# Input projections as seven block products for eight, in a two-block transformer kernel on one core

## Chip, cores, metric

The kernel runs on one core of one Trainium2 chip. The metric is the device time of one execution in microseconds; the median of three runs is taken. All matrices are 32-bit floats.

## What is computed

256 rows of width 1024 pass two transformer blocks. What matters here, in the reference's terms:

```
first block:   x = x + 0.5*ffn1(rms(x));  h = rms(x) @ w_in   (1024 x 4808 + 3072 gates)
               three attentions on slices of h (q, k normed per head), gated, w_out
               x = x + 0.5*ffn2(rms(x))
second block:  x = layer_norm(x)
  2 layers:    h = x @ w_in[l]                                (1024 x 1976)
               MLA and compressed/selected/window attention on slices of h, w_out, layer_norm
               attention over a memory, layer_norm;  conv_ffn, layer_norm
```

## The kernel before

**Panels.** Every weight matrix comes through `ring`, four slots of 2 MB, in panels that are numbered through the program. SyncE loads panel n once `panel_done` has reached n - 3 (`free`, L452); TensorE raises `panel_done` by one at the end of each panel. The mixer's `w_in` is panels 17 to 32: nine of 512 columns, one of 200, six of gates. Each layer begins with four panels of its `w_in`, three of 512 columns and one of 440.

**Seven products for eight.** The gated networks and all down projections already use the Winograd form of Strassen's scheme: activations and weights are cut into 2 x 2 blocks, seven block products replace eight. For that VectorE makes two sums and a difference of each weight panel (`weight_sums`, L1559 to L1574: the results t3, b12 in place, t2), GpSimd makes the fourth (`fourth_sums`, L562 to L574), and VectorE makes sums of the turned activations (`act_sums`). The sums of weights stand in two buffers that alternate with f, the number of the panel among those with sums; so `weight_sums(f)` first waits until panel f - 2 is done:

```
n = FORM_PANELS[f]
if f >= 2:
    dve.wait_ge(panel_done, FORM_PANELS[f - 2] + 1)
```

**Down projection.** `contract` (its products are L795) goes through six panels (4, 4, 4, 4, 4, 2 chunks). The last two are worked together, product by product, in the order LAST; six of the seven products raise `final`, the seventh raises `panel_done` twice, for the fifth panel in the middle and for the sixth at its end. VectorE adds each product to the residual rows as it ends (`gathered`, L1536 and L1534), then does the norm: sums of squares or bn_stats, a wait for ScalarE's reciprocal root (`rstd`, an Ln and an Exp), scaled rows (L1443; in the layers L1463 and L1465). Every engine's instructions run in order, so whatever stands ahead of these additions in VectorE's program holds them up.

**Input projections.** `rows_entry` (L688) transposes tile 0 of the rows (L846; ScalarE copies the result out, L1184), makes its half of the first panel, then does the same with tile 1. `rows_stationary` (L701) makes all further panels: 16 products of 128x128 by 128x512, each of them two instructions in the trace. ScalarE's `evacuate` (L1260) copies them out of PSUM. Ahead of these, ScalarE's order is `rstd` of tile 0, `rstd` of tile 1, then the copies of both tiles' transposes.

**Mixer after the projection.** TensorE's order: gate 0, index heads, gate 1, heads of A, gate 2, four index scores, gate 3, four more, gates 4 and 5, heads of B, heads of C, attention. VectorE norms A's heads (L1789 to L1801), does the index scores with a top-64 selection (L1816 to L1836), then norms B's and C's heads. ScalarE's order follows TensorE's.

**GpSimd.** At the start of each layer it waits for the last down panel, clears three regions (L616, L617, L619) and issues 14 transfers, twelve of which count to `p_in` (the gains of L638 and L639, convolution taps, small weights). TensorE waits for `p_in` after the four panels of `w_in`, ahead of the transposes of the taps; VectorE waits for it ahead of its sums of squares (L1930).

Of the kernel before, what the change touches and what calls it, by code (L numbers as in the profile page):

```python
# [21 lines left out]
ALU = mybir.AluOpType  # L22
# [3 lines left out]
P = 128  # L26
# [48 lines left out]
FIRST_PANELS = [2] * UPS + [1] * DOWNS + [1] * 16 + [1] * 3 + [1] * 2 + [2] * UPS + [1] * DOWNS  # L75
# [35 lines left out]
def turn_bank(b):  # L111
# [3 lines left out]
    if b in (B_N1 + 3, B_N3 + 3):  # L115
        return 3
# [7 lines left out]
def turn_before(b):  # L124
# [4 lines left out]
F_UP1, F_DN1, F_UP2, F_DN2, F_DN = 0, UPS, UPS + DOWNS, 2 * UPS + DOWNS, 2 * (UPS + DOWNS)  # L129
FOURTH_ON_VECTOR = (F_UP1, F_UP1 + 1, F_UP2, F_UP2 + 1)  # L130
FORM_PANELS = list(range(P_UP1, P_UP1 + UPS + DOWNS)) + list(range(P_UP2, P_UP2 + UPS + DOWNS)) + \
    [L_DN + N_LAYER * l + d for l in range(LAYERS) for d in range(DOWNS)]
# [84 lines left out]
def two_blocks_kernel(nc, a, out):  # L217
    ctx = ExitStack()
    with ctx:
# [58 lines left out]
        XS = [w(W_O1 + 512 * k, KD // 2, P) for k in range(3)]  # L278
        slots = w(W_L, 2, 5, 256)
        qk_gain = shared[:, 0:384].rearrange("p (a b) -> p a b", a=6)  # L280
# [98 lines left out]
        ident_in = sem("ident_in")  # L379
# [22 lines left out]

        def quarters(n, chunks, pitch):
# [15 lines left out]
        def stationary(turned_acts, sums, first_tile):  # L419
# [4 lines left out]
            return {1: even[:, :, a1], 2: odd[:, :, a1], 3: sums[2], 4: odd[:, :, a2], 5: sums[0], 6: sums[1], 7: even[:, :, a2]}  # L424
# [14 lines left out]
        def _(sp):  # L439
# [29 lines left out]
            def up(n0, wg, wu):  # L469

                for j in range(UPS):
                    n, c = n0 + j, 256 * j
                    load(n, [(slot(n, KD, 512, 0, 256), wg(c)), (slot(n, KD, 512, 256, 256), wu(c))])
                    if n == 0:
                        bias_inputs()

# [71 lines left out]
        def _(pool):  # L548
# [5 lines left out]
            pool.dma_start(shared[:, 0:384], bass.AP(a["qk_gain"].tensor, 0, [[0, P], [1, 384]])).then_inc(s_in, 16)  # L554
            pool.dma_start(shared[:, 384:640], bass.AP(a["diff_lambda"].tensor, 0, [[0, P], [1, 256]])).then_inc(s_in, 16)
            pool.dma_start(bo_gain, bass.AP(a["diff_out_norm"].tensor, 0, [[0, P], [1, P]])).then_inc(s_in, 16)

            def fourth_sums(fs):

                for f in fs:  # L560
# [3 lines left out]
                    chunks, pitch = 0, 0  # L564
                    for f_up, f_down in ((F_UP1, F_DN1), (F_UP2, F_DN2)):
                        if f_up <= f < f_down:
                            chunks, pitch = KD, 512
                        elif f_down <= f < f_down + DOWNS:
                            chunks, pitch = DOWN[f - f_down], D
                    if f >= F_DN:  # L570
                        chunks, pitch = DOWN[(f - F_DN) % DOWNS], D
# [4 lines left out]
            pool.wait_ge(bias_vec, 1)  # L576
            pool.dma_start(bias_rows, bvec[0:BIAS_HEADS, :]).then_inc(d_out, 16)
# [5 lines left out]
            pool.wait_ge(panel_done, P_WIN)  # L583
# [25 lines left out]
            fourth_sums(range(F_UP2, F_DN))  # L609
            for l in range(LAYERS):  # L610
                if l:
                    pool.wait_ge(panel_done, N_FIRST + N_LAYER * l)
                else:
                    pool.wait_ge(turned, B_MEM + 4)
                    pool.wait_ge(panel_done, N_FIRST)
# [33 lines left out]
                fourth_sums(range(F_DN + DOWNS * l, F_DN + DOWNS * l + DOWNS))  # L649
# [5 lines left out]
        def _(pe):  # L655
# [13 lines left out]
            def weight_stationary(n, g, acts, l=None):  # L669
# [8 lines left out]
                last.then_inc(panel_done, 1)  # L678

            def rows_entry(n, g, width, turn_tile, l=None):  # L680

                n = at(n, N_LAYER, l)
                arrived(n)
                o = group(g, l)
# [1381 lines left out]
```

## Time and profile before

| | |
|---|---|
| median of 3 runs | 1963.92 us (1959.98 to 1966.64) |
| the profiled execution's own time | 1966.44 us |
| its span in the trace | 1964.6 us |
| mean granted TensorE clock | 0.961 |
| TensorE matmul busy | 1855.0 us (94%) |
| VectorE busy | 835.3 us (43%) |
| ScalarE, GpSimd busy | 320.4 us, 152.4 us |
| read from HBM | 262.56 MB, 134 GB/s over the span |

Busy time is the time in which an engine executes. The chain of waits follows the program back from its last instruction, at each step to what released it; what stands on that chain sets the time. In names, psum is the accumulator memory, ring the weight slots, work the large scratch region, x_res the rows, x_t their transpose; SPq and POOLq are the queues from which transfers are issued.

### The profile page before, as it was taken

The numbers are of one execution on the slowest core, as the hardware profiler recorded it, in microseconds if no ns is written. First come the engines' busy times: TensorE is split into PE (matmuls) and PEld (weight loads), VectorE is DVE, ScalarE is ACT, GpSimd is POOL, SyncE is SP. The second block draws the span as 40 slices with busy tenths as digits, with TensorE's granted clock in tenths as the row PEclk, the third lists the DMA queues.
The fourth block names the chain that finished last, engine by engine and source line by source line (L and its number), as shares of the span: only waits on it lengthen the run. The fifth ranks groups of instructions, "written<-read, shape, count | busy, mean of one in ns | idle before, by whom it ended". The sixth has DMA issues, their size and how long they took to land.

```text
span 1964.6 us, 18784 instructions
## 1 busy us (share of the span) xinstructions
PE 1855.0 (94%) x7094; PEld 1253.7 (64%) x7094; DVE 835.3 (43%) x1907; ACT 320.4 (16%) x790; POOL 152.4 (8%) x111
## 2 busy tenths in 40 slices
PE   6999999997899999898999989999899999989997
PEld 5886444543746885446866858884448766678863
DVE  5775400225654776402640125573213620335564
ACT  1111000123501110112520210000023501210000
POOL 1211100000000222300000000001300000000011
PEclk9999999998899999997899999999996999999999
DMA  9644443512054554526014334444443044154540
GB/s 297 198 160 142 170 149 127 189 64 107 1 190 153 169 172 150 197 70 196 1 70 167 129 107 145 156 157 157 143 110 132 1 158 161 45 177 144 170 151 22
DMA packets 162488, 265.39 MB, mean 135 GB/s; under 512 B 4008, under 2 KB 105684, under 8 KB 162270
## 3 DMA queue, kind: packets, MB, share of 16 engines
q1 hardware_dynamic: 157470, 248.18, 37.6%
q0 software_dynamic: 4768, 15.48, 2.4%
q8 instruction: 57, 0.93, 0.2%
q10 hardware_dynamic: 160, 0.52, 0.1%
q14 instruction: 33, 0.27, 0.0%
HBM read 262.56 MB, written 1.08 MB: 134 GB/s over the span
## 4 chain that ended last, share of the span: by engine, by line
PE 90%; ACT 4%; DVE 3%; issue 1%; DMA 1%; DVEq 1%; SPq 0%; ACTq 0%
PE psum L676 21%; PE psum L701 19%; PE psum L739 14%; PE psum L795 13%; PE psum L711 7%; PE psum L913 3%; PE psum L948 3%; PE psum L688 2%; PE psum L846 2%; PE psum L930 2%; PE psum L834 2%; ACT x_t L1184 1%; PE psum L1122 1%; DMA ring<-in_ffn_w_up_dram 1%; ACT work L1184 1%
## 5 line engine op out<-in xcount | busy, mean ns | idle before, releaser
L676 PE MATMUL psum<-x_t,ring 128*128 128x256 f32 x1664 | 365.0, 383 | 4.2 <-ACT x_t L1184 4.2
L676 PEld LDWEIGHTS psum<-x_t,ring 128*128 128x128 f32 x1664 | 319.3, 192 | 49.6 <-ACT x_t L1184 5.4
L701 PE MATMUL psum<-ring,x_t 128*128 128x512 f32 (+2 forms) x672 | 280.6, 579 | 0.0
L701 PEld LDWEIGHTS psum<-ring,x_t 128*128 128x128 f32 x672 | 127.8, 192 | 150.7 <-issue 150.7
L795 PE MATMUL psum<-ring,work 128*128 128x512 f32 x352 | 160.8, 592 | 0.0
L574 POOL TENSOR_TENSOR work<-ring,work 128x1024 f32<-128x1024 f32 (+1 forms) x42 | 102.8, 2447 | 688.8 <-DVE work L1571 688.8
L711 PE MATMUL psum<-ring,x_t 128*128 128x512 f32 x320 | 140.0, 595 | 7.4 <-ACT x_t L1184 7.4
L795 PE MATMUL psum<-work 128*128 128x512 f32 x264 | 122.5, 592 | 0.0
L795 PEld LDWEIGHTS psum<-ring,work 128*128 128x128 f32 x352 | 66.6, 190 | 81.0 <-issue 80.8
L711 PEld LDWEIGHTS psum<-ring,x_t 128*128 128x128 f32 x320 | 60.0, 190 | 81.5 <-issue 71.8
L1687 DVE CUSTOM_DVE_ANT_0 work<-psum,work 128x256 f32<-128x256 f32 (+1 forms) x96 | 31.4, 364 | 174.0 <-PE psum L913 173.8
L2015 DVE TENSOR_SCALAR work<-psum,work 128x256 f32<-128x256 f32 x88 | 47.3, 538 | 127.9 <-PE psum L676 127.9
L913 PE MATMUL psum<-work 128*128 128x256 f32 (+2 forms) x416 | 96.2, 370 | 4.9 <-ACT work L1398 2.2
L1567 DVE TENSOR_TENSOR work<-ring 128x1024 f32<-128x1024 f32 (+1 forms) x46 | 54.0, 1175 | 108.2 <-PE psum L795 102.7
L846 PE MATMUL psum<-ident_flip,work 128*128 128x128 f32 (+3 forms) x456 | 71.9, 299 | 25.8 <-DVE work L1443 9.7
L739 PE MATMUL psum<-ring,x_t 128*128 128x256 f32 x352 | 84.5, 396 | 10.3 <-DMA ring<-in_ffn_w_up_dram 6.6
L701 PE MATMUL psum<-ring,work 128*128 128x512 f32 (+1 forms) x208 | 87.2, 578 | 3.5 <-ACT work L1260 2.1
L795 PEld LDWEIGHTS psum<-work 128*128 128x128 f32 x264 | 49.7, 190 | 62.0 <-issue 60.3
L846 PEld LDWEIGHTS psum<-ident_flip,work 128*128 128x128 f32 (+3 forms) x456 | 56.5, 147 | 49.1 <-issue 21.8
L739 PEld LDWEIGHTS psum<-ring,x_t 128*128 128x128 f32 x352 | 69.8, 200 | 22.0 <-issue 7.6
L948 PE MATMUL psum<-work 128*128 128x64 f32 (+3 forms) x536 | 83.4, 300 | 0.0
L739 PE MATMUL psum<-work,x_t 128*128 128x256 f32 x352 | 83.2, 379 | 0.0
(224 smaller groups left out, 2023.0 us busy)
## 6 DMA issues: line engine op xcount, KB each, us to landing
ring<-in_ffn_w_up_dram SPq DMA_DIRECT2D x66, 1024.0 KB, 7.8
ring<-in_w_in_dram SPq DMA_DIRECT2D x21, 2048.0 KB, 7.8
ring<-in_ffn_w_down_dram SPq DMA_DIRECT2D x20, 2048.0 KB, 7.8
ring<-in_ffn_w_gate_dram SPq DMA_DIRECT2D x22, 1024.0 KB, 5.4
ring<-in_xa_wkv_dram SPq DMA_DIRECT2D x8, 2048.0 KB, 8.2
ring<-in_w_out_dram SPq DMA_DIRECT2D x6, 2048.0 KB, 8.3
ring<-in_xa_wq_dram SPq DMA_DIRECT2D x4, 2048.0 KB, 7.8
ring<-in_xa_wo_dram SPq DMA_DIRECT2D x4, 2048.0 KB, 7.8
```

Of the source, the lines that this page charges most:

```text
L574: nc.gpsimd.tensor_tensor(t4, quarters(n, chunks, pitch)[2], t2, ALU.subtract).then_inc(fourth_ready, 1)
L676: last = mm(o[:, c * T:(c + 1) * T], ring[:, n % RING, k * 512 + c * P:k * 512 + (c + 1) * P], acts[:, k, :], start=(k == 0), stop=(k == K ...
L688: last = mm(o[:, i * 512:i * 512 + width], XT[:, k, i * P:(i + 1) * P], ring[:, n % RING, k * 512:k * 512 + width], start=(k == 0), stop=( ...
L701: last = mm(o[:, i * 512:i * 512 + width], acts[:, k, i * P:(i + 1) * P], ring[:, n % RING, c:c + width], start=(k == 0), stop=(k == kk - 1))
L711: return mm(bank(banks[2 * i + h]), acts[:, c, i * P:(i + 1) * P], ring[:, (n0 + c // 4) % RING, o:o + 512], start=(c == 0), stop=(c == KD ...
L739: last = mm(corners(j)[p], acts[p][:, i, :], rhs[:, i, :], start=(i == 0), stop=(i == KD // 2 - 1))
L795: last = mm(sums[p], acts[p][:, q, :], rhs[:, i, :], start=(q == 0), stop=(q == KF // 2 - 1))
L846: last = nc.tensor.transpose(bank(turn_bank(b))[0:width, c:c + rows_in], x, ident[0:rows_in, 0:rows_in])
L913: last = mm(PS[:, o:o + x["keys"]], q, k[:, 0:x["keys"]], start=(c == 0), stop=(c == len(pairs) - 1))
L948: last = mm(PO[:, c:c + dv], pt, values(x, s, kb), start=first, stop=final)
L1567: v.tensor_tensor(t3, b22, b12, ALU.subtract)
L2015: v.tensor_scalar(dst, src, taps[2], taps[3], ALU.mult, ALU.add)
```

## The change

Nine panels of the mixer's `w_in` and three of each layer's become seven block products each (`project` on TensorE and on VectorE). ScalarE copies one product of each panel out (`project_copies`), VectorE adds up the rest and writes the result. The narrow last panel stays as it was, in banks 6 and 7 (`last_columns`). The sums of the first panel (numbers APART) stand in buffers of their own and are made ahead of the gathering additions. The numbering f grows accordingly. The turned tile-1 activations are no longer overwritten (a fourth sum buffer), since the last columns need them.

ScalarE copies tile 0's transposes out before it waits for tile 1's variance, in all norms but two. The very first panel's gate half has a semaphore of its own, on which the first two products wait; three small loads are issued later on GpSimd. In the mixer, the norms and transposes of B's and C's heads are moved ahead of the index scores on all engines, and `rstd(5, 32)` directly behind `rstd(4, 48)`, ahead of gate 1. In the layers, GpSimd clears its regions and issues the parameters' transfers only after the three block-product panels, and ScalarE's `rstd(14, 4)` stands ahead of the copy of the last columns.

```diff
     def turn_bank(b):
-    if b in (B_N1 + 3, B_N3 + 3):
-        return 3
+    for b0 in (B_N1, B_N2, B_N3) + tuple(E_X + B_LAYER * l for l in range(LAYERS)):
+        if b0 <= b < b0 + 4:
+            return (4, 5, 4, 3)[b - b0]
...
+WINS, LWINS = 9, 3
+APART = (F_WIN, F_LWIN, F_LWIN + F_LAYER)
+FORM_PANELS = list(range(P_UP1, P_WIN + WINS)) + list(range(P_UP2, P_UP2 + UPS + DOWNS)) + \
+    [n + N_LAYER * l for l in range(LAYERS) for n in [L_WIN + j for j in range(LWINS)] + [L_DN + d for d in range(DOWNS)]]
...
         def sums_of_weights(f, chunks, pitch):
+            if f in APART:
+                return [w(o, chunks // 2, pitch // 2) for o in (W_MEM, W_MEM + 1024, W_L)]
...
         sync:
                     if n == 0:
+                        sp.dma_start(*gate).then_inc(first_gate_in, 16)
+                        load(n, [up_part])
                         bias_inputs()
...
         gpsimd:
             for l in range(LAYERS):
-                if l:
-                    pool.wait_ge(panel_done, N_FIRST + N_LAYER * l)
-                else:
-                    pool.wait_ge(turned, B_MEM + 4)
-                    pool.wait_ge(panel_done, N_FIRST)
+                fourth_sums(range(F_LWIN + F_LAYER * l, F_DN + F_LAYER * l))
+                pool.wait_ge(panel_done, L_WIN + N_LAYER * l + LWINS)
                 nc.gpsimd.memset(W[HD:P, V_QTN:V_QTN + 8 * T], 0.0)
...
         tensor:
             def expand(...):
                 def head(j):
-                    arrived(n0 + j)
+                    if n0 + j == 0:
+                        pe.wait_ge(first_gate_in, 16)
+                    else:
+                        arrived(n0 + j)
...
+            def project(n0, count, f0, g0, c0, a0, turn_tile, l=None):
+                acts = stationary(XT, XS, 0)
+                def product(j, p):
+                    rhs = moving(f0 + j, n0 + j, KD, 512)[p]
+                    for i in range(KD // 2):
+                        last = mm(row_corners(j)[p], acts[p][:, i, :], rhs[:, i, :], start=(i == 0), stop=(i == KD // 2 - 1))
+                    return last
+                def head(j):
+                    arrived(n0 + j)
+                    group(g0 + j)
+                    pe.wait_ge(first_out, c0 + j)
+                    product(j, 1).then_inc(first_done, 1)
+                    product(j, 2)
+                def tail(j):
+                    pe.wait_ge(forms_ready, f0 + j + 1)
+                    if j == 0:
+                        pe.wait_ge(acts_ready, a0 + 1)
+                    product(j, 6).then_inc(part_done, 1)
+                    if j == 0:
+                        pe.wait_ge(acts_ready, a0 + 2)
+                    product(j, 7)
+                    product(j, 5).then_inc(part_done, 1)
+                    pe.wait_ge(fourth_ready, f0 + j + 1)
+                    product(j, 4)
+                    product(j, 3).then_inc(panel_done, 1)
+                turn_tile(0)
+                head(0)
+                turn_tile(1)
+                head(1)
+                tail(0)
+                tail(1)
+                for j in range(2, count):
+                    head(j)
+                    tail(j)
+                pe.wait_ge(first_out, c0 + count)
...
-            rows_entry(P_WIN, G_WIN, 512, lambda i: turn_tile(B_N2, 3, 3, i))
-            for j in range(1, 9):
-                rows_stationary(P_WIN + j, [G_WIN + j], XT, KD, 512, 512)
-            rows_stationary(P_WIN + 9, [G_WIN + 9], XT, KD, 512, 200)
+            project(P_WIN, WINS, F_WIN, G_WIN, C_WIN, A_WIN, lambda i: turn_tile(B_N2, 3, 3, i))
+            last_columns(P_WIN + 9, G_WIN + 9, 200)
...
             gate(2)
+            pe.wait_ge(heads_ready, 3)
+            turn_heads(B_B, ...)
+            pe.wait_ge(heads_ready, 4)
+            turn_heads(B_C, ...)
             for u in range(4):
                 index_scores(u)
...
         layers:
-                rows_entry(L_WIN, H_WIN, 512, turn_tile_of(E_X, X, 13, 9, l), l)
-                for j in range(1, 4):
-                    rows_stationary(L_WIN + j, [H_WIN + j], XT, KD, 512, min(512, N_LIN - 512 * j), l)
+                project(L_WIN, LWINS, F_LWIN + F_LAYER * l, H_WIN, C_LWIN + LWINS * l, A_LWIN + 2 * l, turn_tile_of(E_X, X, 13, 9, l), l)
+                last_columns(L_WIN + 3, H_WIN + 3, N_LIN - 1536, l)
                 pe.wait_ge(p_in, at(PARAMS, PARAMS, l))
...
         scalar:
+            def project_copies(k, b0, count, c0, l_norm=None, l=None):
+                def first(j):
+                    act.wait_ge(first_done, c0 + j + 1)
+                    copy(W[:, TEMPS + 1024 * (j % 2):TEMPS + 1024 * (j % 2) + 256], corners(j)[1]).then_inc(first_out, 1)
+                rstd(k, 1, l_norm)
+                turned_rows(b0, XT, l, range(2))
+                rstd(k + 1, 1, l_norm)
+                first(0)
+                turned_rows(b0, XT, l, range(2, 4))
+                for j in range(1, count):
+                    first(j)
...
             rstd(4, 48)
+            rstd(5, 32)
             gate(1)
...
+                project_copies(12 if l == 0 else 19, E_X, LWINS, C_LWIN + LWINS * l, None if l == 0 else l - 1, l)
+                rstd(14, 4, l)
+                last_columns(L_WIN + 3, H_WIN + 3, lambda t: P2[:, t, 1536:N_LIN], N_LIN - 1536, l)
...
         vector:
+            def project(f0, count, g0, c0, columns, row, b_last_turn):
+                dve.wait_ge(turned_out, b_last_turn)
+                mid, last = act_sums(XT, XS, 0)
+                mid.then_inc(acts_ready, 1)
+                last.then_inc(acts_ready, 1)
+                weight_sums(f0 + 1, KD, 512)
+                for j in range(count):
+                    ...
+                    dve.wait_ge(first_out, c0 + j + 1)
+                    dve.wait_ge(part_done, 2 * (c0 + j) + 1)
+                    v.tensor_tensor(two_at(c, t + 256), first[:, None, :].to_broadcast([P, 2, 256]), x, ALU.add)
+                    dve.wait_ge(part_done, 2 * (c0 + j) + 2)
+                    v.tensor_tensor(u43, u2[:, None, :].to_broadcast([P, 2, 256]), y, ALU.add)
+                    v.tensor_tensor(W[:, row + c + 256:row + c + 512], u43[:, 1, :], o[5], ALU.add)
+                    dve.wait_ge(panel_done, FORM_PANELS[f0 + j] + 1)
+                    v.tensor_tensor(two_at(c + 256, row + c), u43, z, ALU.add).then_inc(group_free, 1)
+                    if j + 2 < count:
+                        weight_sums(f0 + j + 2, KD, 512)
...
             for d in range(2, DOWNS):
                 down_sums(F_DN1, d)
+            weight_sums(F_WIN, KD, 512)
             rms_rows(2, 1, *gathered(0, 0.5, 1.0))
+            project(F_WIN, WINS, G_WIN, C_WIN, 0, N_ATT, B_N2 + 4)
...
             down_sums(F_DN2, 5)
+            dve.wait_ge(turned, B_MEM + 4)
+            weight_sums(F_LWIN, KD, 512)
             tile_in, meanwhile = gathered(1, 0.5, 1.0)
...
             for l in range(LAYERS):
-                dve.wait_ge(group_free, at(H_WIN + 2, G_LAYER, l))
+                project(F_LWIN + F_LAYER * l, LWINS, H_WIN, C_LWIN + LWINS * l, 0, N_LIN, at(E_X + 4, B_LAYER, l))
                 dve.wait_ge(p_in, at(PARAMS, PARAMS, l))
...
                 for d in range(2, DOWNS):
                     down_sums(f0, d)
+                if l + 1 < LAYERS:
+                    weight_sums(F_LWIN + F_LAYER * (l + 1), KD, 512)
                 tile_in, meanwhile = gathered(2 + l, 1.0, ALPHA, l)
```

## Rows read from the trace of the kernel before

**Rows 1.** The profile page, part 4: the chain that ended last, by engine.

```profile
PE 90%; ACT 4%; DVE 3%; issue 1%; DMA 1%; DVEq 1%; SPq 0%; ACTq 0%
```

**Rows 2.** The chain in order of time (start us, us, what).

```profile
632.92 12.09 PE psum L739 x56
...
842.39 39.29 PE psum L701 x96
...
1410.41 39.30 PE psum L701 x96
```

**Rows 3.** Groups by line, PE, 256.7 to 366 us: mixer's panels 2 to 9.

```profile
L701 PE MATMUL psum<-ring,x_t 128*128 128x512 f32 x256 | 110.0, 592 | 0.0
```

**Rows 4.** Timeline of PE (start us, us, instruction, idle before): mixer's first.

```profile
240.80 7.13 PE L688 MATMUL psum<-ring,x_t 128*128 128x512 f32 x16 [3.29 <-ACT x_t L1184]
...
249.55 7.13 PE L688 MATMUL psum<-ring,x_t 128*128 128x512 f32 x16 [0.74 <-ACT x_t L1184]
```

**Rows 5.** Timeline of DVE, end of the first down projection.

```profile
218.64 0.69 DVE L1567 TENSOR_TENSOR work<-ring 128x512 f32<-128x512 f32 x1 [8.19 <-PE psum L795]
...
234.71 1.40 DVE L1443 SCALAR_TENSOR_TENSOR work<-x_res,stat,work 128x512 f32<-128x512 f32 x2
```

**Rows 6.** Groups by line, DVE, 221 to 232.3 us.

```profile
L1536 DVE SCALAR_TENSOR_TENSOR x_res<-psum,x_res 128x1024 f32<-128x1024 f32 (+2 forms) x6 | 7.3, 1222 | 4.1 <-PE psum L795 4.1
```

**Rows 7.** Timeline of SP, three down projections' ends.

```profile
235.81 21.27 SPq L460 DMA_DIRECT2D ring<-in_w_in_dram  x3
...
816.73 1.23 SPq L460 DMA_DIRECT2D ring<-in_w_in_dram  x2
...
1386.14 1.23 SPq L460 DMA_DIRECT2D ring<-in_w_in_dram  x2
```

**Rows 8.** Timeline of DVE, start of the kernel.

```profile
18.15 1.23 DVE L1567 TENSOR_TENSOR work<-ring 128x1024 f32<-128x1024 f32 x1 [4.37 <-DMA ring<-in_ffn_w_up_dram]
...
22.07 1.23 DVE L1574 TENSOR_TENSOR work<-ring,work 128x1024 f32<-128x1024 f32 x1
```

**Rows 9.** Timeline of PE, start of the kernel.

```profile
18.26 6.58 PE L739 MATMUL psum<-ring,x_t 128*128 128x256 f32 x16 [6.60 <-DMA ring<-in_ffn_w_up_dram]
```

**Rows 10.** DMA issues, 0 to 5 us: KB each, us to landing.

```profile
ring<-in_ffn_w_gate_dram SPq DMA_DIRECT2D x1, 1024.0 KB, 12.7
```

**Rows 11.** Windows: busy us and count by engine, PEclk, DMA share, GB/s.

```profile
824.00:834.00 10.00, 10.00 (x21) 4.24 (x20) 1.44 (x3) 0.00 (x0) 9.44 (x15) 0.72 1.00 330
```

**Rows 12.** Timeline of DVE, the norm ahead of layer 0.

```profile
812.45 0.69 DVE L1536 SCALAR_TENSOR_TENSOR x_res<-psum,x_res 128x512 f32<-128x512 f32 x1 [1.35 <-PE psum L795]
...
816.79 0.75 DVE L1465 SCALAR_TENSOR_TENSOR x_res<-x_res,stat,work 128x512 f32<-128x512 f32 x1
...
822.45 0.75 DVE L1463 SCALAR_TENSOR_TENSOR x_res<-x_res,work 128x512 f32<-128x512 f32 x1 [0.54 <-ACT stat L1169]
```

**Rows 13.** Timeline of POOL, start of layer 0.

```profile
817.69 1.80 POOL L616 MEMSET work<- 64x2048 f32 x1 [15.14 <-PE psum L795]
...
825.82 0.57 POOL L627 DMA_DIRECT2D work<-in_ln_g_dram  x1 [0.56 <-DVE x_res L1465]
...
833.32 1.17 POOL L647 DMA_DIRECT2D small<-in_nsa_pe_v_dram  x1
```

**Rows 14.** DMA issues of 812 to 840 us.

```profile
small<-in_nsa_pe_v_dram POOLq DMA_DIRECT2D x1, 8.0 KB, 3.8
```

**Rows 15.** Groups by line, DVE, 857 to 860 us.

```profile
L1930 DVE CUSTOM_DVE_ANT_0 work<-work 128x384 f32<-128x384 f32 (+1 forms) x4 | 1.7, 490 | 31.8 <-ACT work L1260 31.8
```

**Rows 16.** Timeline of PE, start of the second network.

```profile
607.79 5.39 PE L739 MATMUL psum<-ring,x_t 128*128 128x256 f32 x16 [2.97 <-ACT x_t L1184]
```

**Rows 17.** Timeline of DVE, the mixer's head norms.

```profile
393.62 3.57 DVE L1801 TENSOR_TENSOR work<-work,shared 128x768 f32<-128x768 f32 x4
...
459.95 2.29 DVE L1789 TENSOR_TENSOR work<-work 128x2048 f32<-128x2048 f32 x1
```

**Rows 18.** Timeline of PE, last transposes ahead of the mixer's attention.

```profile
485.35 1.54 PE L846 MATMUL psum<-ident_flip,work 128*128 128x128 f32 x6 [5.78 <-DVE work L1843]
```

More of the change, by code:

```diff
@@ L1189, in turned_rows, with last_columns, rstd_and_turn @@
                     batch_out(b0 + c, dst[:, 4 * h:4 * h + 4, i * P:(i + 1) * P], P, l)
+            def last_columns(n, g, dst, width, l=None):
+                act.wait_ge(panel_done, at(n + 1, N_LAYER, l))
+                act.wait_ge(group_free, at(g, G_LAYER, l))
+                for i in range(TT):
+                    last = copy(dst(i), bank(6 + i)[:, 0:width])
+                last.then_inc(group_free, 1)
+            def rstd_and_turn(k, b0, l_norm=None, l=None):
+                for i in range(TT):
+                    rstd(k + i, 1, l_norm)
+                    turned_rows(b0, XT, l, range(2 * i, 2 * i + 2))
+            def project_copies(k, b0, count, c0, l_norm=None, l=None):
[9 more added lines that the diff above has]
+                    first(j)
             def first_copies(g0, c0, turn_second_tile, h_batch, flip):
@@ L1315, in _ @@
                 batch_out_keys(B_A + 3 + c, [(ka(4 * c + 2 * j), ka(4 * c + 2 * j + 1)) for j in range(2)])
+            nc.scalar.preload_act_table_set(logs_and_exps)
+            rstd(6, 10)
+            act.wait_ge(sig_in, 1)
+            activation(lam[:, 2:4], lam[:, 0:2], ACT.Exp).then_inc(sig_exp, 1)
             gate(2)
+            batch_out(B_B, P1[:, 0, 768:1280])
+            act.wait_ge(turned, B_B + 2)
+            activation(qb(2), bank(turn_bank(B_B + 1))[:, 0:T], ACT.Copy)
+            activation(qb(3), bank(turn_bank(B_B + 1))[:, T:512], ACT.Copy).then_inc(turned_out, 1)
+            for c in range(2):
+                batch_out_keys(B_B + 2 + c, [(kb(4 * c + 2 * j), kb(4 * c + 2 * j + 1)) for j in range(2)])
+            batch_out(B_C, P1[:, 0, C_IQ:C_IQ + 512])
+            batch_out_keys(B_C + 1, [(kc(0), kc(1))])
             for u in range(4):
@@ L1807, in _ @@
             dr()
+            head_norm(5, C_BQ, ((8, 2), (8, 3))).then_inc(heads_ready, 1)
+            head_norm(6, C_CQ, ((4, 4), (1, 5)))
+            dr()
+            for i in range(TT):
+                for s in range(2):
+                    last = v.tensor_copy(dup[:, i, 1, s * HD:(s + 1) * HD], P1[:, i, C_CK:C_CK + HD])
+            last.then_inc(heads_ready, 1)
+            for j in range(2):
+                v.tensor_tensor_reduce(out=SCR[:, 64 * j:64 * j + 64], in0=lam_in[:, 2 * j, :], in1=lam_in[:, 2 * j + 1, :],
+                                       scale=1.0, scalar=0.0, op0=ALU.mult, op1=ALU.add, accum_out=lam[:, j:j + 1])
+            dr()
+            v.tensor_copy(lam[:, 6:8], lam[:, 0:2]).then_inc(sig_in, 1)
+            dve.wait_ge(sig_exp, 1)
+            v.tensor_tensor(lam[:, 4:5], lam[:, 2:3], lam[:, 3:4], ALU.subtract)
+            dr()
+            v.tensor_scalar(lam[:, 4:5], lam[:, 4:5], LAM_INIT, None, ALU.add)
+            v.tensor_scalar(bo_gain, bo_gain, 1.0 - LAM_INIT, None, ALU.mult)
+            dr()
             for i in range(TT):
```

181 lines of the change are left out of this document (80 added, 101 removed).

## The prediction

> **What bounds the kernel now.** I read the page first: TensorE carries 90% of the chain that ended last [rows 1], so a block product saved is time saved, and any wait put in front of TensorE is time lost. Then the chain in order of time, for what one panel costs. A panel of 512 columns takes 110.0 / 8 = 13.75 us [rows 3]; a panel of seven block products in the second network takes 12.09 us [rows 2], that is 1.73 for each product. Last, the timelines of VectorE, SyncE and GpSimd around the three places where a down projection ends and an input projection begins, since there the change puts new work into engines that run in order.
>
> **The gain of the products.** 13.75 - 12.08 = 1.67 us for each of 9 + 3 + 3 = 15 panels: 25.0 us. Beside it VectorE does three sums a panel (3.9 us [rows 8]) and four additions that are shorter than those, GpSimd one; 12 us of products cover them. One panel of 2 MB in 12.09 us is what the second network already loads. Cover gone, VectorE's sums would add at most 3.9 us a panel; nothing in the network's rows shows it.
>
> **The first panel's sums ahead of the gathering.** This is the term I take to decide. `weight_sums(F_WIN)` has f = 17 and waits for the panel of f - 2, the fifth of six down panels. That one is worked together with the sixth and counted only in the last of their seven products. SyncE waits for the same count: it issues at 235.81, 816.73 and 1386.14 us [rows 7], 0.7 us before the down projection ends. Before, VectorE's additions began in the shadow of the products, and the six large ones (7.3 us of work [rows 6]) were through 4 us before the end. Now they queue behind three sums that can't start until 235.8.
>
> Mixer: 235.8 + 3.8 (three sums of 1.23 with their gaps [rows 8]) = 239.6; six additions with gaps, 7.6, to 247.2; from there to the first scaled half 3.2 as before (232.2 to 234.71 + 0.7 [rows 5, 6]), so 250.4, where it was 235.4. The second half, its transposes and copy bring TensorE's first product to 252.7; it was 240.8 [rows 4], 3.3 us of it idle, most of that ScalarE's order. The first two products (16 instructions) take 3.45 at full clock. Then the turn of tile 1, 1.8 (240.80 + 7.13 to 249.55 [rows 4]), two more products 3.45, ten products 17.3, seven panels 84.6.
>
> **The clock after the gap.** TensorE now idles for some 14 us. After 4.3 us of idling or near-idling ahead of [rows 4] 16 instructions of 512 columns kept full speed (7.13); ahead of layer 0 the granted clock averaged 0.72 over 10 us (a mix of its two levels, 1.2 and 2.4 GHz) [rows 11]; after 6.6 us of idle at the start 16 instructions of 256 took 6.58 for 3.45 [rows 9]. A gap of 14 us is nearest to the last, so I take 3.1 more at each place. The Trainium skill ("TensorE: Matmul & The Clock Gate", section "HAM oscillation — how this bites in real kernels") says that gaps of idling between bursts throw TensorE back to the lower clock each time; it agrees with rows 9 and 11 and not with rows 4, and by the latter alone the sum would be 9 us smaller.
>
> So the mixer's ninth panel ends at 252.7 + 6.6 + 1.8 + 20.7 + 84.6 = 366.4. It ended at 366.7 (the groups' window, 256.7 + 110.0 [rows 3]). **Nine panels gain 0.3 us in all.**
>
> Layer 0: 816.7 + 3.8 + 7.6 = 828.1; to the first half 4.4 as in [rows 12] (813.1 to 817.5), 832.5; second half 1.5; transposes and copy 1.6: 835.6. + 6.6 + 1.8 + 20.7 + 12.1 = 876.8 for the end of the third panel; it was 842.39 + 27.5 = 869.9 [rows 2, 3]: **+6.9**. Layer 1: 1386.1 + 18.9 + 41.2 = 1446.2 against 1410.41 + 27.5 = 1437.9: **+8.3**. Three panels save only 5 us, and the gap costs more.
>
> **GpSimd's parameters.** Before, it cleared its regions from 817.69 and issued the transfers from 825.82 to 833.32 [rows 13], long before anyone asked. Now it waits for the third panel's end T: + 0.2 signal, + 7.6 (8.1 less the 0.56 it waited for VectorE), + 7.5 from first to last issue, + 3.8 to landing [rows 14] = T + 19.1. TensorE's last columns end at T + 11.8 (39.30 - 27.5 [rows 2]). VectorE's sums of squares wait for the same transfers: 2.2 with its scalar step [rows 15], ScalarE's root 0.6 (its 0.54 is in [rows 12]), and ScalarE, whose `rstd(14, 4)` now stands ahead of the last copy, copies the columns out only at T + 22.0 instead of T + 12.0. TensorE's transposes wait for that copy. **+10.0 a layer, +20.0.** The landing is 2.6 less at best if the transfer ran in no time; under the load of the start a transfer took 12.7 [rows 10], 9 more.
>
> **The rest.** Start: the gate half lands at 2.12 + 12.7 = 14.8 [rows 10], TensorE began at 18.26 [rows 9], so up to 3.4; the second panel's landing follows, I take **-3**, between 0 (all goes into that wait) and -6 (the loads speed up). Second network: tile 0's transposes were done at 604.8, the copy waited for tile 1's root until 606.7, TensorE idled 2.97 [rows 16], 0.7 of it needed: **-2.3**. Ahead of the layers' last network tile 1's rows come later than that copy: 0. Head norms: the 5.8 us wait for C's heads [rows 18] goes. In its place ScalarE stands ahead of gate 1 until VectorE has done A's gains (to 397.2) and B's squares and sums, 2 x 2.29 [rows 17], until 402.2; then a root and a table load, so gate 1 and the copies of A's heads come 2.6 late. B's and C's transposes after gate 2 cost 6 us of ScalarE's copies, the first index scores begin 1.5 us late behind them. From the end of gate 2 to the attention I count 67.5 before and 64 after: **-1**, from -4 to +3.
>
> **Sum.** -0.3 + 6.9 + 8.3 + 20.0 - 3 - 2.3 - 1 = **+28.6 us**. The profiled execution took 1966.44, the median is 1963.92; put on the median that is **1992.5**.
>
> **Rivals.**
> *A: the products win (5%).* It needs VectorE's first sums out of the way when the additions start, near 221 us and not 235.8, if the count came early or the wait did not bind. Then the mixer's ninth panel would end at 348.9 (-17.8), layer 0 and 1 at -8.2 and -6.7; with the parameters' +20 and -6.3 of the rest: -19 us, 1945. Each us earlier at the three places gives 3; at 9.5 us earlier it is no change. For: VectorE is idle 8.19 us before its last down sums [rows 5], so there is room in time. Against: the order of the program and SyncE's rows 7.
> *B: only the gathering stalls (8%).* GpSimd's work is ready with the last columns, if clearing and issuing overlap more than in rows 13. Then +8.6: 1972.5.
> *C: both waits and more (7%).* The parameters land as in rows 10, +9 a layer, and the low clock lasts into the transposes and small products after each wait, 3 us a place: +27 more, 2020.
> *D: seven products are not cheaper than eight,* being bound by weight loads at 256 columns: 56 instructions in 12.09 us [rows 2] speak against it; I give it nothing.
> The forecast has 80%.
>
> **How the numbers follow.** The forecast's own bounds are -9 (clock), -3 and +3 (gaps), +5 to +18 (landing), -3 to +4 (heads), which do not all fall together: 1981 to 2008. That leaves out A, B and half of C, under 2 in 10. A measurement of this kernel tells about 0.3% from no change. Faster 0.05 (A), same 0.01, slower 0.94.
>
> **What would show it.** In the new profile VectorE's three sums (L1567's successors) at 236 to 240 us right after an idle wait for TensorE, and the additions behind them; TensorE idle for some 14 us before each `project`; 1.73 us a product and 12.1 a panel; GpSimd's clears after the third panel of each layer, and the copy of 440 columns 10 us after the products that it copies. If the additions run in the shadow of the down projection, the forecast is wrong and A holds; if TensorE goes on to the transposes at once after the last columns, B does.

## The result, and the profile after

The changed kernel takes **1993.62 us** (median of 4 runs, 1991.39 to 1995.94) where the kernel before took 1961.95 on the same chip (1958.25 to 1966.64): 1.016 times as long, 95% interval 1.0134 to 1.0187. The profiled execution took 1993.5 us, its span is 1991.7 at a mean granted clock of 0.950 (before: 1964.6 at 0.961). So the profiles differ by 27.1 us and the medians by 31.7; every split below is of the 27.1.

The page of the changed kernel, busy time and the chain by engine:

```profile
PE 1827.2 (92%) x7454; PEld 1318.4 (66%) x7454; DVE 933.7 (47%) x2024; ACT 311.1 (16%) x775; POOL 187.4 (9%) x126
...
PE 84%; DVE 5%; ACT 3%; issue 3%; DMA 1%; POOL 1%; DVEq 1%; SPq 0%; POOLq 0%; ACTq 0%
```

TensorE's share of the chain fell from 90% [rows 1] to 84%: there is less work in it and more waiting. The products do what they should. In the chain in order of time (start us, us, what) 488 instructions, 61 block products of eight, take 105.59 us, 1.73 a product:

```profile
257.67 105.59 PE psum L802 x488
```

**Where the down projection meets the norm.** VectorE's timeline around the end of the first down projection (start us, us, instruction, idle before and what ended it), to be held against [rows 5]:

```profile
215.32 0.69 DVE L1654 TENSOR_TENSOR work<-ring 128x512 f32<-128x512 f32 x1 [8.19 <-PE psum L861]
...
232.50 1.23 DVE L1654 TENSOR_TENSOR work<-ring 128x1024 f32<-128x1024 f32 x1 [14.95 <-PE psum L861]
...
235.10 1.23 DVE L1658 TENSOR_TENSOR work<-ring 128x1024 f32<-128x1024 f32 x1
236.24 7.55 DVE L1621 SCALAR_TENSOR_TENSOR x_res<-psum,x_res 128x2048 f32<-128x2048 f32 x6
...
245.91 1.42 DVE L1528 SCALAR_TENSOR_TENSOR work<-x_res,stat,work 128x512 f32<-128x512 f32 x2
```

L1654 to L1658 are the three sums of the first panel's quarters. VectorE idles 14.95 us ahead of them, until the last products of the down projection; the six additions of 7.55 us, which it had done in the shadow of those products before, come behind them. TensorE in the same stretch, and at layer 0 and its gathering, where [rows 4] and the end of [rows 2] stood before:

```profile
228.00 5.31 PE L861 MATMUL psum<-ring,work 128*128 128x512 f32 x12
...
246.72 1.97 PE L912 MATMUL psum<-ident_flip,work 128*128 128x128 f32 x8 [13.40 <-DVE work L1528]
249.37 6.69 PE L802 MATMUL psum<-ring,x_t 128*128 128x256 f32 x16 [0.69 <-ACT x_t L1247]
...
257.67 3.72 PE L802 MATMUL psum<-ring,x_t 128*128 128x256 f32 x16 [0.74 <-ACT x_t L1247]
...
822.32 1.12 PE L912 MATMUL psum<-ident_flip,x_res 128*128 128x128 f32 x4 [14.99 <-DVE x_res L1550]
...
825.61 5.31 PE L802 MATMUL psum<-ring,x_t 128*128 128x256 f32 x16 [0.69 <-ACT x_t L1247]
...
865.43 11.98 PE L844 MATMUL psum<-ring,x_t 128*128 128x440 f32 x32
889.60 0.56 PE L912 MATMUL psum<-ident_flip,work 88*128 88x88 f32 x2 [12.19 <-DMA small<-in_nsa_pe_v_dram]
893.21 8.49 PE L912 MATMUL psum<-ident_flip,work 128*64 128x128 f32 x42 [3.05 <-ACT work L1247]
```

13.40 and 14.99 us of idling ahead of the turns, then products at a lower clock (6.69 and 5.31 for the 3.72 that the same 16 instructions take at 257.67), and 12.19 us ahead of the gathering (the wait for a layer's parameters and the transposes behind it). The waits, in total, count and longest, show that these are all the large ones that are new (the 24.1 of the last row also hold a wait at the kernel's start, 9.7 us long before the change):

```profile
PE psum L912 <- DVE x_res L1550: 39.1, 8, 15.0
...
PE psum L912 <- DMA small<-in_nsa_pe_v_dram: 25.5, 2, 13.3
PE psum L912 <- DVE work L1528: 24.1, 2, 13.4
```

**Where the gathering waits.** GpSimd's timeline from the end of layer 0's third panel, against [rows 13], and the leg of the chain behind it in each layer:

```profile
865.66 1.80 POOL L636 MEMSET work<- 64x2048 f32 x1 [13.88 <-PE psum L802]
...
873.18 0.57 POOL L647 DMA_DIRECT2D work<-in_ln_g_dram  x1
...
880.65 1.19 POOL L667 DMA_DIRECT2D small<-in_nsa_pe_v_dram  x1
```

```profile
880.65 8.90 DMA small<-in_nsa_pe_v_dram
...
1467.60 9.81 DMA small<-in_nsa_pe_v_dram
```

GpSimd clears its regions only at the panel's end and issues its last transfer 15.2 us later, and that transfer takes 8.90 and 9.81 us to land, not the 3.8 of [rows 14].

**The split.** TensorE's first instruction of each stage in both traces, after less before: start of the first down projection -3.3; from there to the end of the mixer's ninth panel 0.0; heads, attention and the branches' first product -3.0; from there into the second network -3.9; the rest of it 0.0; second down projection to the end of layer 0's third panel +6.0, from there to the transposes of 128 rows in the gathering +14.5; layer 0's remainder -3.9; layer 1 the same, +8.0, +15.7 and -2.7; the tail -0.3. Together +27.1.

Not all of these are the change's doing. A layer's remainder has the same TensorE instructions in the changed kernel and in eight of the runs below, and over these nine traces it takes 433.9 to 437.6 us in layer 0 and 431.0 to 435.6 in layer 1. The changed kernel's own 433.9 is the lowest of the nine. The -3.9 and -2.7 are about as large as that spread.

### The profile page after: what moved, and what is told of

The parts are those of the page before. It is cut to its first block, busy times and chain, and to the rows that moved or that the text cites. A ratio compares the mean times of both kernels' runs of the same rounds, so it can differ in the third digit from the quotient of the medians.

```text
span 1991.7 us, 19748 instructions
## 1 busy us (share of the span) xinstructions
PE 1827.2 (92%) x7454; PEld 1318.4 (66%) x7454; DVE 933.7 (47%) x2024; ACT 311.1 (16%) x775; POOL 187.4 (9%) x126
## 4 chain that ended last, share of the span: by engine, by line
PE 84%; DVE 5%; ACT 3%; issue 3%; DMA 1%; POOL 1%; DVEq 1%; SPq 0%; POOLq 0%; ACTq 0%
PE psum L696 21%; PE psum L746 13%; PE psum L861 13%; PE psum L709 8%; PE psum L802 7%; PE psum L719 7%; PE psum L979 3%; PE psum L1014 3%; PE psum L912 3%; PE psum L996 2%; PE psum L900 1%; ACT x_t L1247 1%; PE psum L1185 1%; DMA small<-in_nsa_pe_v_dram 1%; DMA ring<-in_ffn_w_up_dram 1%
## 5 line engine op out<-in xcount | busy, mean ns | idle before, releaser
L594 POOL TENSOR_TENSOR work<-ring,work 128x1024 f32<-128x1024 f32 (+1 forms) x57 | 138.0, 2421 | 894.6 <-DVE work L1658 894.6
L719 PE MATMUL psum<-ring,x_t 128*128 128x512 f32 x320 | 140.0, 595 | 7.4 <-ACT x_t L1247 7.4
L1654 DVE TENSOR_TENSOR work<-ring 128x1024 f32<-128x1024 f32 (+1 forms) x61 | 72.3, 1186 | 151.1 <-PE psum L861 148.5
L912 PE MATMUL psum<-ident_flip,work 128*128 128x128 f32 (+3 forms) x456 | 76.2, 313 | 68.0 <-DMA small<-in_nsa_pe_v_dram 25.5
L719 PEld LDWEIGHTS psum<-ring,x_t 128*128 128x128 f32 x320 | 60.0, 190 | 81.5 <-issue 71.8
L979 PE MATMUL psum<-work 128*128 128x256 f32 (+2 forms) x416 | 91.5, 356 | 4.8 <-ACT work L1484 2.2
L709 PE MATMUL psum<-ring,x_t 128*128 128x512 f32 x192 | 87.3, 615 | 0.0
L746 PE MATMUL psum<-ring,work 128*128 128x256 f32 x352 | 83.2, 379 | 0.0
L746 PEld LDWEIGHTS psum<-ring,x_t 128*128 128x128 f32 x352 | 68.8, 197 | 14.8 <-ACT x_t L1247 3.0
```

The lines of the kernel that those rows point to most:

```text
L594: nc.gpsimd.tensor_tensor(t4, quarters(n, chunks, pitch)[2], t2, ALU.subtract).then_inc(fourth_ready, 1)
L709: last = mm(o[:, i * 512:i * 512 + width], acts[:, k, i * P:(i + 1) * P], ring[:, n % RING, c:c + width], start=(k == 0), stop=(k == kk - 1))
L719: return mm(bank(banks[2 * i + h]), acts[:, c, i * P:(i + 1) * P], ring[:, (n0 + c // 4) % RING, o:o + 512], start=(c == 0), stop=(c == KD ...
L746: last = mm(corners(j)[p], acts[p][:, i, :], rhs[:, i, :], start=(i == 0), stop=(i == KD // 2 - 1))
L912: last = nc.tensor.transpose(bank(turn_bank(b))[0:width, c:c + rows_in], x, ident[0:rows_in, 0:rows_in])
L979: last = mm(PS[:, o:o + x["keys"]], q, k[:, 0:x["keys"]], start=(c == 0), stop=(c == len(pairs) - 1))
```

## The experiments

Three theories were open. *Mine:* two new waits, for a panel count in front of the three norms and for GpSimd in front of the two gatherings, cost more than the products gain. *The clock:* the idling matters as much for the low clock behind it as for itself. *The head norms:* ScalarE's new order in the mixer gives something or takes it. All ten runs below have the kernel before beside them on the same chip (medians 1962.56, 1963.72 and 1963.34 us; the first, with 13 runs, belongs to e1 to e4, the second to e5 to e8, the third to e9 and e10).

**e1_no_form_wait** takes the new wait's cause away: the panels in APART, F_WIN and both F_LWIN among them, have forms of their own, so their sums need no older panel to be through.

```diff
-                if f >= 2:
+                if f >= 2 and f not in APART:
```

> The changed kernel, but the three panels whose sums stand in buffers of their own (APART) no longer wait for the panel of f - 2. My theory (VectorE's program order holds the gathering additions back until 0.7 us before the down projection's end): the additions run in the products' shadow again, the first block product of the mixer starts some 14 us earlier plus 3 us of clock, those of the layers some 15 us earlier each; 47 us less than the changed kernel, about 1946 us. Rival 1 (the work of the three sums costs, not the wait): only 3 x 3.8 us less, about 1982 us. Rival 2 (TensorE starts earlier but then waits for sums or parameters): under 10 us less.

Measured: 1944.80 us (1943.35 to 1947.71), ratio 0.992 (0.9903 to 0.9936). As expected to 1.2 us: this wait costs 48.8 us at its three places. TensorE's timeline ahead of layer 0 in this run:

```profile
785.46 5.31 PE L861 MATMUL psum<-ring,work 128*128 128x512 f32 x12
790.99 0.66 PE L912 MATMUL psum<-ident_flip,x_res 128*128 128x128 f32 x4 [0.21 <-DVE x_res L1550]
...
793.82 3.72 PE L802 MATMUL psum<-ring,x_t 128*128 128x256 f32 x16 [0.69 <-ACT x_t L1247]
```

0.21 us of idling where it was 14.99, and the first 16 instructions are back at 3.72.

**e2_params_first** leaves that wait and takes the other one: GpSimd does the first panel's sum, issues the layer's parameters, and only then turns to the other panels' sums, the count and the clearing.

```diff
-                fourth_sums(range(F_LWIN + F_LAYER * l, F_DN + F_LAYER * l))
-                pool.wait_ge(panel_done, L_WIN + N_LAYER * l + LWINS)
...
+                fourth_sums([F_LWIN + F_LAYER * l])
...
+                    fourth_sums(range(F_LWIN + 1 + F_LAYER * l, F_DN + F_LAYER * l))
+                    pool.wait_ge(panel_done, L_WIN + N_LAYER * l + LWINS)
...
```

> The changed kernel, but GpSimd issues the layer's parameters behind the first panel's fourth sum, ahead of the other two fourth sums and of the clearing. My theory (TensorE, VectorE and ScalarE wait for the parameters after the last columns): the transposes of the layer follow the last columns within 1.5 us, 14 us less a layer, about 1965 us. Rival (the wait is for the clearing or for the copy of the last columns, whatever the parameters do): under 5 us less. A second rival: the transfers' issue delays the other fourth sums, and the block products wait for them by up to 9 us a layer, so that about 10 us are left of the gain.

Measured: 1964.88 us (1963.21 to 1965.95), ratio 1.0019 (1.0008 to 1.0029). As expected: 28.7 us for the two gatherings.

**e3_both** has both edits.

> Both edits together. If the two waits are separate causes, their gains add: 47 + 28 = 75 us less than the changed kernel, about 1918 us, 44 us under the kernel before. If one hides behind the other, it is within 10 us of the better of the two.

Measured: 1914.45 us (1911.49 to 1919.01), ratio 0.9765 (0.9745 to 0.9786). The two gains of 48.8 and 28.7 give 79.2 together: they are costs of separate places, and the two waits are more than the whole loss. TensorE in e3, mixer and gathering:

```profile
226.65 5.31 PE L862 MATMUL psum<-ring,work 128*128 128x512 f32 x12
231.80 1.04 PE L913 MATMUL psum<-ident_flip,work 128*128 128x128 f32 x8
233.57 3.72 PE L803 MATMUL psum<-ring,x_t 128*128 128x256 f32 x16 [0.74 <-ACT x_t L1248]
...
833.42 11.98 PE L845 MATMUL psum<-ring,x_t 128*128 128x440 f32 x32
845.24 0.32 PE L913 MATMUL psum<-ident_flip,work 88*128 88x88 f32 x2
846.68 1.04 PE L913 MATMUL psum<-ident_flip,work 128*64 128x128 f32 x8 [1.13 <-ACT work L1248]
```

It turns from the down projection to the transposes and from the last columns to the gathering without a gap.

**e4_orders_only** is the kernel before with ScalarE's orders, its head norms and the first gate half as changed, and eight block products: the part of the change that isn't the products. One of its places stands here; norms 0, 8, 12, 17 and 19, the gate half and the head norms are edited as in the change.

```diff
-            rstd_tiles(2)
-            turned_rows(B_N2, XT)
+            rstd_and_turn(2, B_N2)
...
```

> The kernel before with the rest of the change alone: ScalarE's order at the norms, the first gate half, the moved head norms; eight products as before. My theory: -3.3 us at the start, -2.3 at the second network, -1 at the heads as predicted, and since the down projections' additions are on time here, another 2.3 at the mixer's and each layer's first panel: 13 us less than the kernel before, about 1949 us. Rival (these orders cost nothing or are hidden): within 3 us of it, 1960 us.

Measured: 1937.28 us (1930.57 to 1942.08), ratio 0.9868 (0.9841 to 0.9895): 25 us, twice what I gave it. The start gave -5.3, and nearly all the rest, 17 us, is at the norms ahead of a projection:

```profile
232.96 7.13 PE L692 MATMUL psum<-ring,x_t 128*128 128x512 f32 x16 [0.74 <-ACT x_t L1192]
...
806.67 7.13 PE L692 MATMUL psum<-ring,x_t 128*128 128x512 f32 x16 [0.69 <-ACT x_t L1192]
```

At layer 0 these 16 instructions took 10.21 us in the kernel before: 3.1 of the 6.1 us won there are the clock's. Turning tile 0 while tile 1's root is still out shortens the gap, and in this trace the clock does not fall behind the shorter one; the next run shows that it can. e3 less e4 is 22.8 us, the products' own gain, predicted as 25.0. The single runs of e4 lie 11.5 us apart, so I also take it from the traces: the nine panels of the mixer take 125.6 us in e4 and 110.8 in e3, the three of each layer 43.2 and 39.4, together 22.4.

**e10_heads_moved_back** is e4 with the head norms in their old place: gates, index scores and the roots of B's and C's heads in the order of before, and VectorE's and TensorE's parts with them.

```diff
-            rstd(5, 32)
...
+            for u in range(4):
+                index_relu(u)
+            gate(3)
...
+            rstd(5, 32)
...
```

> The kernel before with ScalarE's order at the norms and the first gate half alone; head norms as before. Against e4, which had the head order too and took 25 us less than the kernel before where I expected 13: if the head order is worth nothing, as e7 against e3 says, this takes the same 24 to 25 us less, about 1938 us; if the head order carried the surplus, about 1950 us.

Measured: 1938.31 us (1930.04 to 1948.34), ratio 0.988 (0.9839 to 0.9921): 1.0 from e4, so the head order is worth nothing that can be told, and e4's surplus is not its doing. Layer 0 has the same instructions, the same order and the same wait as in e4, and yet other times:

```profile
809.12 8.83 PE L692 MATMUL psum<-ring,x_t 128*128 128x512 f32 x16 [0.69 <-ACT x_t L1192]
```

That is 8.83 us for 7.13, at a granted clock of 0.81 from 809 to 818 us where e4 had 1.00: the low clock behind the short gap after all.

**e7_heads_as_before** asks the same with seven products: e3 with the old head order.

> The kernel with both waits gone (e3), but the order of head norms, head transposes and index scores of the kernel before. I predicted the new order to be worth 1 us. The traces give the stretch from the last columns to the second branch product as 188.9 us before and 188.4 in e3, so about 1915 us, at most 3 us over e3.

Measured: 1915.20 us (1911.68 to 1921.31), ratio 0.9756 (0.9735 to 0.9776), e3 to 0.8 us. The old wait is back in its list of waits, and it costs nothing in the total:

```profile
PE psum L913 <- DVE work L1961: 5.8, 1, 5.8
```

In e3 ScalarE and then TensorE stand elsewhere instead:

```profile
380.24 0.23 ACT L1231 ACTIVATE stat<-stat 128x32 f32<-128x32 f32 x1 [12.21 <-DVE stat L1513]
```

```profile
383.71 2.91 PE L913 MATMUL psum<-ident_flip,work 128*128 128x128 f32 x12 [3.35 <-ACT work L1248]
```

**e8_root_late** is e3 with the root of B's heads behind the copies of A's heads, so that ScalarE doesn't stand in front of these.

```diff
-            rstd(5, 32)
...
+            rstd(5, 32)
             rstd(6, 10)
```

> The kernel with both waits gone (e3), but rstd(5, 32) moved from ahead of gate 1 to behind the copies of A's heads. If gate 1 and those copies come late for VectorE's sake, as predicted and as ScalarE's 12.2 us wait in e3 shows, TensorE's 3.35 us wait ahead of A's third pair of heads goes: 2.6 us less than e3, about 1912 us. Rival: VectorE's norms come late instead, and TensorE waits for B's and C's heads: no gain or up to 2 us more.

Measured: 1911.64 us (1910.16 to 1913.62), ratio 0.9735 (0.972 to 0.9749). The best version, 2.65% ahead of the kernel before; its 2.8 us over e3 are not told apart from nothing, since the intervals meet. The wait itself did shrink, from 3.35 us to 0.79 in the trace.

**e5_clock_kept** fills the new gaps of the changed kernel with 28 products of the identity into a free bank ahead of each first turn (they add nothing to the output), to keep the clock up.

```diff
+                pe.wait_ge(turned_out, at(warm, B_LAYER, l))
+                for i in range(28):
+                    mm(bank(4)[:, 0:256], ident, idf[:, 0:256], start=True, stop=True)
```

> The changed kernel, with 28 products of 256 columns (of constants, into a bank that nobody reads; 12 us of work) put on TensorE in the gap ahead of each input projection, so that it is busy while VectorE adds up. It tells the clock's part of the gap from the waiting. If the slow first products (6.69 us for 3.45 in the mixer, 5.31 in layer 0) are the clock's answer to the idle gap: -4 us in the mixer (transposes 0.9, products 3.2), -3 a layer, together 10 us less than the changed kernel, about 1984 us. If the clock's part is none: same time as the changed kernel, 1993 us; if the additional work gets in the way: up to 3 us a place more.

Measured: 1995.03 us (1991.79 to 1995.92), ratio 1.0153 (1.0137 to 1.017): nothing gained, a miss. TensorE's timeline, mixer and layer 0:

```profile
231.28 12.25 PE L827 MATMUL psum<-ident_flip 128*128 128x256 f32 x56
...
246.84 3.72 PE L802 MATMUL psum<-ring,x_t 128*128 128x256 f32 x16 [0.69 <-ACT x_t L1250]
...
804.37 12.25 PE L827 MATMUL psum<-ident_flip 128*128 128x256 f32 x56
819.52 0.66 PE L915 MATMUL psum<-ident_flip,x_res 128*128 128x128 f32 x4 [2.90 <-DVE x_res L1553]
822.80 6.18 PE L802 MATMUL psum<-ring,x_t 128*128 128x256 f32 x16 [0.69 <-ACT x_t L1250]
```

In the mixer the clock stayed up: 3.72 for 6.69, 3.6 us less from the start of the down projection to the end of the panels. At layer 0 TensorE idled only 2.90 us behind the filling, and the 16 instructions still took 6.18, at a granted clock of 0.59; at layer 1 it idled 2.82 and they took 6.00. So the filling paid at one place of three. That the total does not show even these 3.6 us proves nothing about the clock: later stretches that the edit does not touch came out longer (from the mixer's last columns to the second network +2.7, layer 0's remainder +3.5), and they vary by as much among the runs that do not differ there. What the runs show is that the forecast 10 us are not to be had this way; whether the 3.6 stay in the total is not shown.

**e6_sums_behind** leaves the wait and moves it: VectorE's sums of the first panel come behind the norm's own instructions, at all three places.

```diff
-            weight_sums(F_WIN, KD, 512)
...
+            weight_sums(F_WIN, KD, 512)
```

> The changed kernel, with the first panel's three sums on VectorE behind the gathering and the norm and not ahead of them; the wait for the panel of f - 2 stays. By my theory (what counts is what the wait stands in front of) nearly all of the 47 us that taking the wait away gave comes back: the sums are now 3.8 us late and hold the activations' sums back by 1 to 2 us a place, about 1948 us. Rival (the sums belong to the path wherever they stand, so their 3.8 us each come on top): 1956 us.

Measured: 1952.68 us (1947.9 to 1955.55), ratio 0.9941 (0.9924 to 0.9957). The order wins 40.9 of the 48.8 us back, 4.7 less than I took: the first product that needs the sums now waits, 1.19 us in the mixer and 2.11 at layer 0, and one VectorE instruction is four times as long as its neighbours. VectorE, then GpSimd, then TensorE in the mixer:

```profile
240.07 0.69 DVE L1670 TENSOR_TENSOR work<-x_t 128x512 f32<-128x512 f32 x1
240.83 2.68 DVE L1672 TENSOR_TENSOR work<-work,x_t 128x512 f32<-128x512 f32 x1
243.60 0.69 DVE L1674 TENSOR_TENSOR work<-x_t 128x512 f32<-128x512 f32 x1
```

```profile
240.23 2.73 POOL L594 TENSOR_TENSOR work<-ring,work 128x1024 f32<-128x1024 f32 x1 [22.85 <-DVE work L1658]
```

```profile
243.66 3.69 PE L802 MATMUL psum<-work 128*128 128x256 f32 x16 [1.19 <-DVE work L1672]
```

The 2.68 us of L1672 lie beside GpSimd's L594 and run on past its end at 242.96 by 0.55, about what an unhindered one (0.69) needs. The Trainium skill ("SBUF — State Buffer", section "Who interferes with whom") says that VectorE's second pair of SBUF ports is the one that GpSimd uses, and that the one that holds it shuts the other out. This trace agrees: layer 0 shows the same pair, 2.67 beside 2.72 us. And in the changed kernel, where GpSimd does nothing at that moment, the same instruction takes 0.69 (at 258.42).

**e9_loads_held** asks why the parameters land late in the changed kernel: SyncE holds the two compression weights of a layer back until the layer's twelve parameter transfers are in.

```diff
+                sp.wait_ge(p_in, 16 * 12 * (l + 1))
```

> The changed kernel, but SyncE issues the two loads of the compression weights (nsa_w_k, nsa_w_v) only once the layer's parameters have landed. In the changed kernel the last parameter took 8.9 and 9.8 us from issue to landing, before 3.8, and these two loads run just then. If they are what slows the landing: 3.8 us again, some 5 us less a layer, about 1983 us. If the landing is slow for another reason (the parameters among themselves), it stays at 9 us: 1993 us.

Measured: 1984.97 us (1981.51 to 1985.81), ratio 1.0112 (1.0093 to 1.0131): 8.7 us less than the changed kernel, as expected. The DMA rows (KB each, median us to landing) of the changed kernel and then of e9, and SyncE's issues in the changed kernel:

```profile
small<-in_nsa_pe_v_dram POOLq DMA_DIRECT2D x2, 8.0 KB, 9.4
```

```profile
small<-in_nsa_pe_v_dram POOLq DMA_DIRECT2D x2, 8.0 KB, 4.0
```

```profile
865.63 1.43 SPq L484 DMA_DIRECT2D ring<-in_nsa_w_k_dram  x2
877.44 1.31 SPq L484 DMA_DIRECT2D ring<-in_nsa_w_v_dram  x2
```

The count that lets GpSimd start at 865.66 lets SyncE load at 865.63, and the second pair goes out at 877.44, into the parameters' last transfers. In the kernel before the parameters were in by 837 us (833.32 of [rows 13] and 3.8), long before the third panel's end at 869.7. With the loads held, TensorE's wait for the parameters falls from 12.19 to 7.09 us at layer 0:

```profile
882.30 0.56 PE L913 MATMUL psum<-ident_flip,work 88*128 88x88 f32 x2 [7.09 <-DMA small<-in_nsa_pe_v_dram]
```

## Why the prediction was right, and where its steps were off

1992.5 was forecast for 1993.62, and the side and the cause were right: e1 and e2 take one wait each and win 48.8 and 28.7 us, e3 takes both and is faster than the kernel before. The precision is luck in good part: the gatherings came out 10 us dearer than forecast, and against that stand 1.6 us at the second network, 2.0 around the heads and 6.6 in the layers' remainders that the forecast had not, the last two of which are about as large as the spread between runs.

**The sums ahead of the norm: right, nearly to the number.** The first product of `project` was put at 252.7 on the old clock of the trace; it came at 249.37 in a trace that starts 3.3 us sooner, so at 252.7. At layer 0 it was put at 835.6 and came at 825.61 with 10.2 us won by then, 835.8. The low clock behind the gap was put at 3.1 us a place: 6.69 for 16 instructions in the mixer is 3.0 over 3.72, 5.31 at layer 0 is 1.6 over, 5.69 at layer 1 is 2.0. So nine panels gave 0.0 (forecast -0.3), layers 0 and 1 +6.0 and +8.0 (forecast +6.9 and +8.3). The forecast's 366.7 for the old end of the ninth panel was read from where a window began; by its instructions that panel ended at 366.4, which is where the forecast put the new end. Rival A is dead: VectorE's wait did bind. But A's number was mis-sized as well. 1945 kept the gatherings' +20, and e1, where exactly that happens, measured 1944.80; that agreement too hides a gatherings' term that was 10 too small and other terms that were together too small by about as much.

**The parameters: right in kind, too small by 5 a layer.** Forecast +10.0, measured +14.5 and +15.7. The step that failed is "+ 3.8 to landing [rows 14]": it measured 8.90 and 9.81. I had the bound from the start of the kernel (+9) and kept it for the range; the count that GpSimd waits for is also SyncE's, and I did not ask what else it lets go. e9 shows it: with the compression weights held the landing is 4.0 and 8.7 us come back. Had I taken the loaded landing, the term would have been +15 a layer and the sum 2002.5, worse than the forecast, because the other terms were too small.

**ScalarE's order: too small.** Forecast -2.3 at the second network and 0 ahead of layers; measured -3.9 there. In the trace of the kernel before, the first 16 instructions of the second network take 5.39 [rows 16], after 3.72: the wait of 2.97 us cost 1.7 us of clock as well, and I counted the wait alone. e4 shows the same in the layers without the new waits, 10.21 to 7.13. In the changed kernel the larger gaps swallow that part at three places. The stretches behind the gatherings came out 3.9 and 2.7 us shorter, which I had at 0. There is no single wait in them, only a somewhat higher granted clock (900 to 1300 us: 0.95 for 0.94), and over the runs the same instructions vary by 3.7 and 4.6 us there. So nothing of the change has to be behind them; what moves the clock there stays open.

**The start and the head norms: right.** -3 forecast, -3.3 measured, though that trace is the lowest: the ten others with the same start have 4.1 to 6.3 us. The heads were put at -1; the mixer's heads to the branches' first product came to -0.9, then 2.2 more in that product itself, which ran its first 24 instructions in 10.57 us for 12.74, the clock again (in e10 they take 13.44, in e4 10.57). e7 and e10 find nothing in the head order. That the old 5.8 us wait [rows 18] goes and ScalarE stands elsewhere was said; that the two cancel is now measured twice.

**The clock as an amount to win.** In the prediction each place stood as +3.1, and ahead of e5 I took some 10 us to be had back by filling. e5 shows that this was right at one place of three: in the mixer the price is there and can be had back, in the layers it was not with gaps of 2.90 and 2.82 us left.

**The products.** 25.0 forecast, 22.8 measured as e3 less e4. In the mixer a panel gains 1.65 us of the 1.67 forecast, in the layers 1.26. The part left out is at tile 1's turn: in e3 it takes 2.83 us at layer 0 (797.68 to 800.51) for the 1.8 forecast, since TensorE, through with its first 16 instructions in 3.72 us and not 7.13, waits for VectorE's scaled rows of tile 1 there.

## What to carry to other kernels

A step that is moved ahead brings the waits of its helper with it. Here a buffer's reuse count, needed for panels that share a form, was taken along by three panels that share none, and cost 49 us in a kernel that had 23 to win: look in each helper for the wait that this caller doesn't need, and at what stands behind it on an engine that works in order. When a wait is put on a count, list everyone else who waits for that count, because all of them start at that moment. And fix what TensorE waits for before its clock: with the gap gone the mixer's first 16 instructions took 3.72 us in each of the five runs without it, those of layer 0 in three of the five (5.32 and 5.41 in e7 and e8), while filling the gaps got the clock back at one place of three and nothing that the total shows.

## What the hardware showed that was not expected

- **A small transfer's landing depends on its company.** The same 8 KB of GpSimd's queue took 3.9 us to land before, 9.4 with two weight loads issued at that time, 4.0 with these held back (medians of the two layers).
- **The clock behind a short gap isn't settled by the gap's length.** 2.90 us of idling behind 12.25 us of filling (e5, layer 0) was followed by 6.18 us for 16 instructions of 256 columns, 4.3 us ahead of [rows 4] by full speed, 14.99 us at layer 0 by 5.31, less than the 6.18 behind the short one. With the same instructions and the same wait of 0.69 us at layer 0, 16 instructions of 512 columns took 7.13 us in e4 and 8.83 in e10. The level of the products or the filling ahead of the gap was full in each.
- **One VectorE sum took 2.68 us instead of 0.69** beside a GpSimd sum of 2.73 us (e6), which an order that looks free can bring about; without one beside it, it took 0.69 in the changed kernel.
